# Attention slots: an older unit's transposed-weight copies after the new unit's mask and exponentials, and the value products after scores and transposes

**Profile.** One profiled execution on the slowest core, in us unless ns is written; L12 is line 12 of the kernel. 1 busy time (PEld: TensorE's weight loads), 2 busy tenths in 40 slices (PEclk: granted clock), 3 DMA queues, 4 the chain that ended last, 5 costly groups with the idle time before them and its releaser, 6 DMA issues.

```text
span 2158.7 us, 29924 instructions
## 1 busy us (share of the span) xinstructions
PE 2080.6 (96%) x10076; PEld 1725.4 (80%) x10076; DVE 1301.8 (60%) x1693; ACT 1111.9 (52%) x1685; POOL 470.1 (22%) x659
## 2 busy tenths in 40 slices
PE   9989999999889999999889999999999999999998
PEld 8767888888767888897668888857888888888886
DVE  6654333465645233466554433367999999998995
ACT  5553333243553333344552322126888888877884
POOL 3343011211343011212420011101212222122233
PEclk9999999999999999999999999999999999999999
DMA  8203332353113232442113314387998698999892
GB/s 241 79 30 100 99 97 78 124 192 104 50 40 111 88 98 88 161 166 80 34 59 98 98 60 143 150 331 263 358 384 324 233 357 283 388 383 368 291 353 69
DMA packets 108880, 380.47 MB, mean 176 GB/s; under 512 B 13538, under 2 KB 19859, under 8 KB 83188
## 3 DMA queue, kind: packets, MB, share of 16 engines
q1 hardware_dynamic: 91812, 335.64, 43.0%
q0 software_dynamic: 16976, 43.61, 7.4%
HBM read 403.83 MB, written 34.60 MB: 203 GB/s over the span
## 4 chain that ended last, share of the span: by engine, by line
PE 45%; DMA 4%; DVE 3%; ACT 3%; issue 2%; POOL 1%; POOLq 0%; SPq 0%; DVEq 0%; ACTq 0%
PE main L574 3%; PE main L576 3%; PE main L575 3%; PE main L2115 3%; PE main L2113 3%; PE main L2114 3%; PE aux L2099 3%; DMA held_wu<-w_up_e 3%; PE main L2101 3%; PE aux L2101 3%; PE aux L2100 3%; PE main L2100 3%; PE main L2099 3%; PE main L555 2%; PE main L557 2%
## 5 line engine op out<-in xcount | busy, mean ns | idle before, releaser
L1051 DVE TENSOR_TENSOR w_lo<-raw,w_hi 128x1024 fp32r<-128x1024 f32 (+1 forms) x216 | 250.0, 1178 | 271.7 <-ACT w_hi L786 271.3
L786 ACT ACTIVATE w_hi<-raw 128x1024 fp32r<-128x1024 f32 (+1 forms) x216 | 211.4, 1005 | 142.2 <-PE main L576 74.0
L574 PE MATMUL main<-e_g_hi,w_hi 128*128 128x512 f32 x576 | 237.0, 411 | 5.1 <-DVE qT_lo L1313 5.1
L576 PE MATMUL main<-e_g_hi,w_lo 128*128 128x512 f32 x576 | 227.0, 394 | 0.0
L575 PE MATMUL main<-e_g_lo,w_hi 128*128 128x512 f32 x576 | 226.5, 393 | 0.0
L2259 DVE TENSOR_TENSOR e_d_lo<-held_wd,e_d_hi 128x2048 fp32r<-128x2048 f32 x76 | 173.8, 2289 | 54.3 <-ACT e_d_hi L2185 54.0
L555 PE MATMUL main<-w_hi,e_g_hi 128*128 128x512 f32 (+1 forms) x560 | 202.7, 362 | 0.9 <-DVE e_g_lo L1065 0.9
L557 PE MATMUL main<-w_hi,e_g_lo 128*128 128x512 f32 (+1 forms) x560 | 199.5, 356 | 0.0
L556 PE MATMUL main<-w_lo,e_g_hi 128*128 128x512 f32 (+1 forms) x560 | 199.3, 356 | 0.0
L2259 DVE TENSOR_TENSOR e_u_lo<-held_wu,e_u_hi 128x2048 fp32r<-128x2048 f32 x76 | 173.5, 2284 | 12.9 <-ACT e_u_hi L2185 12.9
L2259 DVE TENSOR_TENSOR e_g_lo<-held_wg,e_g_hi 128x2048 fp32r<-128x2048 f32 x76 | 173.6, 2284 | 3.8 <-ACT e_g_hi L2185 3.8
(11 more groups left out here) (390 smaller groups left out, 4771.7 us busy)
## 6 DMA issues: line engine op xcount, KB each, us to landing
held_wg<-w_gate_e SPq DMA_DIRECT2D x78, 1024.0 KB
held_wu<-w_up_e SPq DMA_DIRECT2D x78, 1024.0 KB
held_wd<-w_down_e SPq DMA_DIRECT2D x76, 1024.0 KB
raw<-w_in SPq DMA_DIRECT2D x120, 512.0 KB, 3.7
raw<-w_proj_b SPq DMA_DIRECT2D x24, 512.0 KB, 3.8
raw<-w_proj_a SPq DMA_DIRECT2D x24, 512.0 KB, 3.9
raw<-w_out SPq DMA_DIRECT2D x24, 512.0 KB, 4.4
raw<-w_in SPq DMA_DIRECT2D x24, 256.0 KB, 4.3
```

Of the source, the lines that this page charges most:

```text
L574: pe.matmul(out, hi[:, k, :], tokens(mov_hi, k), start=(k == 0), stop=False)
L576: mm = pe.matmul(out, lo[:, k, :], tokens(mov_hi, k), start=False, stop=(k == KT - 1))
L786: act.activation(hi, buf, ACT.Copy).then_inc(w_hi_done, 1)
L1051: dve.tensor_tensor(lo, buf, hi.bitcast(F32), ALU.subtract).then_inc(w_split, 1)
```

**Timings so far.**

| What | Value |
|---|---|
| Median of three runs | 2162.93 us |
| The profiled execution | 2160.73 us |
| Its span in the profile | 2158.7 us |
| PE busy | 2080.6 us, 96% of the span |
| DVE busy | 1301.8 us, 60% |
| ACT busy | 1111.9 us, 52% |
| POOL busy | 470.1 us, 22% |
| Granted TensorE clock, mean | 0.994 |

**Computes.**

```
s = jnp.einsum('bqgrd,bkgd->bgrqk', qi, ki).astype(jnp.float32) * scale
s = jnp.where(valid, s, NEG)
p = jax.nn.softmax(jnp.concatenate([s, sink_l], axis=-1), axis=-1)[..., :-1]
o = jnp.einsum('bgrqk,bkgd->bqgrd', p.astype(vi.dtype), vi)
```

**Patch.** In `attend(g, s)` of three engines one block of code changes places; no instruction is added or removed, and no wait is changed. In the diff, the first two pieces are PE's, the next two ACT's, the last two DVE's. On ACT the `pT_hi` copy of unit s-4 goes from the front of the slot to behind the exponentials of unit s. On DVE the `pT_lo` subtraction of unit s-4 goes from the front of the slot to behind the mask and the bias of unit s. On PE the value products go from the front of the slot to behind the scores of unit s and the transposes of unit s-3.

```diff
@@ -598,8 +598,6 @@
 
         def attend(g, s):
 
-            if s % REP == 0 and s >= 2 * REP:
-                values(g, s // REP - 2)
             if s < NU:
                 i, n, r = unit(s)
                 kv = i // GT
@@ -625,6 +623,8 @@
                 for c in range(len(chunks(g, unit(u)[1]))):
                     mm = pe.transpose(bank[:, c * P:(c + 1) * P], pr[u % 4][:, c * P:(c + 1) * P], ident)
                 mm.then_inc(pt_ps, 1)
+            if s % REP == 0 and s >= 2 * REP:
+                values(g, s // REP - 2)
         def values(g, i):
 
             kv, n = divmod(i, GT)
@@ -866,15 +866,6 @@
         square_x(0, 3)
 
         def attend(g, s):
-            if 0 <= s - 4 < NU:
-                u = s - 4
-                i, n, r = unit(u)
-                w = len(chunks(g, n))
-                act.wait_ge(pt_ps, NU * g + u + 1)
-                if r == 0 and i:
-                    act.wait_ge(o_ps, NQT * g + i)
-                act.activation(pT_hi[:, 0:w, r, :], pt_bank[u % 2][:, 0:w * P].rearrange("p (c q) -> p c q", c=w),
-                               ACT.Copy).then_inc(pt_hi_done, 1)
             if s < NU:
                 i, n, r = unit(s)
                 h = REP * (i // GT) + r
@@ -886,6 +877,15 @@
                                scale=rsq[:, s:s + 1], accum_out=stat[:, s % 8, 2:3])
                 act.activation(stat[:, s % 8, 3:4], stat[:, s % 8, 1:2], ACT.Exp,
                                bias=sink[:, h:h + 1]).then_inc(exp_done, 1)
+            if 0 <= s - 4 < NU:
+                u = s - 4
+                i, n, r = unit(u)
+                w = len(chunks(g, n))
+                act.wait_ge(pt_ps, NU * g + u + 1)
+                if r == 0 and i:
+                    act.wait_ge(o_ps, NQT * g + i)
+                act.activation(pT_hi[:, 0:w, r, :], pt_bank[u % 2][:, 0:w * P].rearrange("p (c q) -> p c q", c=w),
+                               ACT.Copy).then_inc(pt_hi_done, 1)
             if s == 1:
                 act.wait_ge(q_roped, 8 * g + 8)
                 for x in range(1 + (g > 0)):
@@ -1315,13 +1315,6 @@
 
         def attend(g, s):
 
-            if 0 <= s - 4 < NU:
-                u = s - 4
-                i, n, r = unit(u)
-                w = len(chunks(g, n))
-                dve.wait_ge(pt_hi_done, NU * g + u + 1)
-                dve.tensor_tensor(pT_lo[:, 0:w, r, :], pt_bank[u % 2][:, 0:w * P].rearrange("p (c q) -> p c q", c=w),
-                                  pT_hi[:, 0:w, r, :].bitcast(F32), ALU.subtract).then_inc(pt_ready, 1)
             if s < NU:
                 i, n, r = unit(s)
                 h = REP * (i // GT) + r
@@ -1344,6 +1337,13 @@
                 dve.wait_ge(s_masked, NU * g + s + 1)
                 dve.tensor_scalar(st[:, 1:2], st[:, 0:1], nrsq[:, s:s + 1], nsink[:, h:h + 1],
                                   ALU.mult, ALU.min).then_inc(negm_ready, 1)
+            if 0 <= s - 4 < NU:
+                u = s - 4
+                i, n, r = unit(u)
+                w = len(chunks(g, n))
+                dve.wait_ge(pt_hi_done, NU * g + u + 1)
+                dve.tensor_tensor(pT_lo[:, 0:w, r, :], pt_bank[u % 2][:, 0:w * P].rearrange("p (c q) -> p c q", c=w),
+                                  pT_hi[:, 0:w, r, :].bitcast(F32), ALU.subtract).then_inc(pt_ready, 1)
             if s == 2:
                 for x in range(1 + (g > 0)):
                     dve.wait_ge(va_hi_done, VA_SPLIT[g] - (g > 0) + x)
```

**Outcome.** Change in run time: +0.41%.

The changed kernel takes 2170.9 us in the median of six runs (2169.95 to 2174.91), the kernel before 2162.93 in its own six (2161.24 to 2165.43). The ratio is 1.0041 with a 95% interval of 1.0028 to 1.0054: slower by some 8 us.

A forecast was written before the change was run, and what follows sets the result against it. The alternating loop of ACT and DVE, 2.77 us a round, was taken to bound the kernel. Terms -0.9 + 2.5 - 1.6 + 2.9 = +2.9 us a group, +9 for three, gave 2170, named as 2171; range 2157 to 2181.

The forecast's parts named there:

- The loop's rounds: ACT and DVE alternate in attention; the change shifts copies by one unit and each round stays 2.77 us.
- Other work changes sides: In the loop, 12.4 us of ACT's other work leave the round, 11.5 of DVE's enter: -0.9 us a group.
- PE loses its lead: Scores late in six value-product slots, 6.1 us, less 3.6 of copies' waits that go: +2.5 us a group.
- The prediction's own signs: Expected in the profile, among others: masks waiting some 10 us for scores, copies about as much for value products.
- Both ends: Loop start: mask 4 sooner, -1.6 us a group; loop end: PE's last transposes and value products later, +2.9.
- The sum: All terms over the attention of three groups: +2.9 us a group, +9 us in all.
- A draw: Rival: scores come half as late, 3 us a group instead of 6.1, so 2160 to 2163 us; chance 0.18.
- Much slower: Rival: ordinary slots, 2.72 against 2.77 us, go over, adding 13 us, 2184; chance 0.07.
- The wait simply goes: Rival: value products' 23.3 us wait for pT_lo vanishes, 2137 us, or 2149 with half; faster in all, chance 0.13.

The follow-up runs named there:

- the fourth experiment: Changed kernel, but from slot 30 on ACT and DVE do copy and low part ahead of exponential and mask again: 2168.81 us.
- the seventh: Kernel before, with ACT's other work between copy and exponential and the value products behind scores and transposes, copies in front: 2132.37 us.
- the fifth: Kernel before, with ACT's other work (w_hi, qT_hi, oT_hi, tanh) moved between copy and exponential: 2124.85 us.
- the third: Changed kernel, with DVE's other work (w_lo, oT_lo, qT_lo) put between bias and low part, beside the exponential: 2148.82 us.
- the second experiment: Kernel before, with only PE's part of the change, value products behind scores and transposes: 2164.62 us.
- sixth: Kernel before, with ACT's other work between copy and exponential and the sink's small exponential also behind the copy: 2115.57 us.
- The first two experiments: Kernel before with only ACT's and DVE's part of the change, 2200.45 us; kernel before with only PE's part, 2164.62 us.
- eighth: Changed kernel, with DVE's other work beside the exponential and the sink's exponential behind the copy: 2140.32 us.

**Why the prediction was right, by its steps.**

**The loop's rounds.** Right: 2.77 us, with the alternation turned.

**Other work changes sides.** Right in both halves, each tried by itself: some 32 us in the loop (38 in all) for ACT's 37, and 22.1 us for the 22.8 of DVE's that were not covered. That the change as a whole moves little is the difference of two such sums. The rows of after agree with the overlap used for it: mask 31 starts 0.47 us after a low part that takes 0.56 (662.46 and 662.93), 0.09 early, as in the earlier trace rows (0.08 from the figures printed there). The sentence of the Trainium skill that the prediction sets against the rows ("VectorE: DVE Perf Modes", section "The DRAIN you can't avoid") is only half of what that section says: it goes on that a next instruction that is not held starts earlier. In neither trace does this pair of instructions wait for the end, so the rows agree with the second half.

**PE loses its lead.** Right in size for the lateness; too much was taken off for it, and one of its two paths was taken to vanish that did not. The six slots of group 1, from the mask of the slot to the next, and the same slots in the fourth experiment, whose code is the changed kernel's up to slot 30:

| Slot | 8 | 12 | 16 | 20 | 24 | 28 |
|---|---|---|---|---|---|---|
| late, predicted, us | 0.1 | 1.0 | 1.5 | 2.2 | 0.3 | 1.0 |
| stretch, changed kernel | 3.37 | 5.23 | 3.93 | 4.59 | 5.63 | 3.61 |
| late, changed kernel | 0.0 | 1.3 | 1.4 | 2.1 | 1.7 | 0.8 |
| stretch, fourth experiment | 3.38 | 5.23 | 3.92 | 4.59 | 4.46 | 3.61 |

(Late is the stretch less the round and the DVE work that the prediction sets beside it: 3.36, 3.9, 2.5, 2.5, 3.9, and 2.77 for slot 28.) Five of six are within 0.3 us. Slot 24 is the exception, and 1.2 us of it is the clock: the fourth experiment's same slot takes 4.46 us, with a clock granted at 1.00. Without the drop the six come to some 6.3 us, against the prediction's 6.1.

The prediction then took off 3.6 us of copies' waits for value products, which were to vanish, from the earlier trace rows. These waits of ACT in the kernel before, in groups 0 and 1:

```profile
136.95 0.39 ACT L876 ACTIVATE pT_hi<-aux 128x256 fp32r<-128x256 f32 x1 [0.93 <-PE aux L642]
...
605.43 0.49 ACT L876 ACTIVATE pT_hi<-aux 128x384 fp32r<-128x384 f32 x1 [1.82 <-PE aux L642]
...
657.27 0.49 ACT L876 ACTIVATE pT_hi<-aux 128x384 fp32r<-128x384 f32 x1 [0.70 <-PE aux L642]
```

The last lies behind mask 31 (654.68), so its 0.7 us are no part of the loop. The middle one is the slot that takes 0.93 us in group 0, and about 0.9 of its 1.82 are a drop of the clock that I did not see (below): the prediction read a granted clock of 0.98 as costing nothing, and the 0.98 of groups 1 and 2 in the earlier trace rows is such drops. So 2.0 of the 3.6 were there to be won, and with the prediction's own 6.1 the net is 6.1 - 2.0 = 4.1 instead of 2.5. With the other work's -0.9 that is +3.2 a group, 9.6 in all, from mask 4 to mask 31. Measured were 10.8, of which the drops have 1.4: they cost the changed kernel 1.2 + 1.2 + 1.3 us (slot 24 takes 5.64, 5.63 and 6.35 in the three groups, 4.47, 4.46 and 5.04 in the fourth experiment), and the kernel before 1.1 + 1.2 (mask 15 to mask 16 takes 4.71 and 4.54 us in groups 1 and 2, 3.33 in group 0, which kept its clock; 0.24 of group 1's are its third key block, 2.77 against 2.53 in an ordinary round). 9.4 against 9.6, which is closer than terms of group 1, taken for all three, can promise.

That these waits go is also the step that failed in kind. The prediction's own signs have copies waiting for value products for about 10 us, which does not fit with taking them off. They came to 17.5 us on one bank and 1.3 + 1.9 + 1.4 on the other; between mask 4 and mask 31 of the three groups they were 7.6 us before and are 12.0 now. Group 1, answering to the earlier trace rows:

```profile
ACT pT_hi L887 <- PE aux L642: 5.6, 3, 3.4
...
ACT pT_hi L887 <- PE main L642: 1.9, 2, 1.0
```

3.4 of the 5.6 are the copy at 668.63, behind the last exponential, and belong to the end. The other 4.1 are 1.03, 1.22, 0.88 and 0.96 us in slots 12, 16, 20 and 24. They lie inside the stretches of the table, so they are not added to the sum again; but they are a second path to a late mask, beside the scores. By the list of waits masks wait for scores in slots 20, 24 and 28 only (0.98, 0.57 and 0.74 us). Slot 16 has the copy, the low part, the last scores and the next mask:

```profile
614.35 0.49 ACT L887 ACTIVATE pT_hi<-aux 128x384 fp32r<-128x384 f32 x1 [1.22 <-PE aux L642]
...
614.87 0.56 DVE L1345 TENSOR_TENSOR pT_lo<-aux,pT_hi 128x384 fp32r<-128x384 f32 x1 [2.72 <-ACT pT_hi L887]
...
615.01 0.28 PE L618 MATMUL aux<-kT_hi,qT_lo 128*128 128x256 f32 x1
...
615.35 0.41 DVE L1335 CUSTOM_DVE_ANT_0 pr<-aux,mask 128x256 f32<-128x256 f32 x1
```

The mask follows the low part by 0.48 us, as in a round in which nothing is late, and the scores are done at 615.29: with earlier scores it would have come no sooner. The prediction explains all six by the scores alone. As before the change, the copy of unit s-4 waits for the value products of slot s. Where all other work is hidden, the experiments part the two paths: in the seventh, with the copies in front, no mask between mask 4 and mask 31 waits for scores, and this stretch is still 7.0 us longer over the three groups than in the fifth, with copies that wait 7.4 us more for value products; the turned loop of the third adds 11.8. In the changed kernel itself the two were not parted.

**Both ends.** The start was put at -1.6 a group and came to -1.1, -2.0 and -2.3. The end was put at +2.9 and came to +2.5, +2.9 and +2.5.

**The sum.** Predicted +8.7 against the profiled execution of before: -4.8 at the start, +4.8 between, +8.7 at the end. Measured in the trace -5.4, +10.8, +7.9. The step that was mis-sized is the 3.6 us taken off in *PE loses its lead*, 1.6 a group too much: these waits do not go, and 1.6 of them were a clock drop and a wait outside the loop. The median (+8.0) is nearer to the prediction than this trace is, since the profiled execution is one of the two slowest of six. Its mean clock is also the lowest of them (0.993; the others 0.995 or 0.996), but the other slow one has 0.995, so the clock isn't shown to be what sets them apart, nor how often slot 24 loses it. The profiled execution of before, in turn, is faster than its median. With the mis-sized term put right the working gives some +13.5; that the forecast of 2171 meets the median so well is therefore partly luck.

**The rivals.** *A draw* (2160 to 2163) fell with the lateness, which came at its full size and not at half. *Much slower* did not come: an ordinary round is still 2.77 us. *The wait simply goes* would have given 2137 to 2149. It fell by the second experiment as well as by the result: with the wait removed and nothing else, the time stays. The Trainium skill's rule in "Perfetto Trace Analysis", section "Optimization Strategy", to make come sooner what the important engine waits for, is not against this: the change made `pT_lo` come no sooner, the fifth and sixth experiments did, and gained 38 and 47 us.

**What to carry to other kernels.**

When a wait comes in nearly every turn with one length, write down the cycle of instructions that produces it, and ask of each edit whether it shortens that cycle; moving the instruction that waits only changed who waits here (2164.62), and turning the cycle left its round at 2.77 us. What shortens it is to take work that nothing in the cycle needs out of its chain, into the idle time that one of its engines has anyway: here ACT's, 1.27 us in each round. An order of one engine is not good or bad by itself: the value products' place was worth nothing, 30 us or -7.5 us, by where the copies stood and how long the round was.

**What the runs showed of the hardware that was not expected.**

TensorE's clock fell for a few microseconds in the middle of a stretch that is 80% busy. Around slot 24 of group 1 in the changed kernel (2 us each, columns as above):

```profile
636.00:638.00 2.00, 0.27 (x3) 0.30 (x4) 0.84 (x3) 2.00 (x5) 0.88 (x3) 1.00 0.82 254
638.00:640.00 2.00, 2.00 (x9) 1.64 (x8) 0.33 (x3) 1.06 (x4) 0.90 (x3) 0.69 0.02 8
640.00:642.00 2.00, 2.00 (x6) 1.56 (x5) 1.13 (x2) 1.47 (x3) 0.87 (x2) 0.50 0.02 4
```

PE was busy for 0.27 of the 2 us ahead, waiting 1.91 us for a low part; 1.0 us after it had started again the granted clock went from the upper level to the lower (0.50, 1.2 of 2.4 GHz). The kernel before has such drops too, in groups 1 and 2:

```profile
595.93 0.52 PE L626 MATMUL main<-ident,pr 128*128 128x128 f32 x3 [0.48 <-DVE pT_lo L1323]
597.82 0.66 PE L574 MATMUL main<-e_g_hi,w_hi 128*128 128x512 f32 x1 [1.36 <-DVE qT_lo L1313]
...
601.64 0.47 PE L574 MATMUL main<-e_g_hi,w_hi 128*128 128x512 f32 x1
```

There PE waited 0.48 and 1.36 us, and then ran at the lower level for some 3 us; the value products of slot 16 came late by it, and with them the copy of 605.43. In the changed kernel these two drops are gone, and one in slot 24 of each group has come. But the fourth experiment has the same wait in the same slot of group 1 (1.92 us) and kept its clock, so the wait alone does not decide it, and what does is open. The first two experiments have such drops too; in the attention stretches of the profiled executions of the third to eighth experiments the clock stays at 1.00. The mean clock (0.994 before, 0.993 after) shows none of this: a drop of 3 us in a round that sets the pace costs over 1 us, and is seen only in the durations of single matmuls and in the clock of short stretches.
